# Modulation rows in pairs: two weight units scaled and added by ScalarE and VectorE before TensorE's sum over partitions

## The edit

The first four units stay as they were. Each later pair of units (n, n+1) is first reduced to one tile. ScalarE scales unit n in place by silu(c), one factor per partition (`scale_unit`). VectorE multiplies unit n+1 by its factors and adds the result into unit n's slot (`sum_units`). TensorE multiplies that sum with ones, once for the pair. Both slots are given back after this matmul. In addition `outputs(g)` is issued ahead of the second pair of units instead of behind it.

```diff
--- before.py
+++ after.py
@@ -250,6 +250,7 @@
     y_ps, y_sum, y_gated, ysq, yms, yrt, yn_ready = (c.sem(n) for n in ("y_ps", "y_sum", "y_gated", "ysq", "yms", "yrt", "yn_ready"))
     yT_ps, yT_sb, out_ps = c.sem("yT_ps"), c.sem("yT_sb"), c.sem("out_ps")
     ssd_dve, ssd_act = c.sem("ssd_dve"), c.sem("ssd_act")
+    pair_scaled, pair_summed = c.sem("pair_scaled"), c.sem("pair_summed")
 
     ident = c.cst[:, C_ID:C_ID + P]
     xn = b.yT[:].rearrange("p a t -> p (a t)").rearrange("p (q d) -> p q d", q=4)
@@ -355,6 +356,8 @@
 
         @block.tensor
         def _(pe):
+            all_ones = c.cst[:, C_ONE:C_ONE + 32].unsqueeze(1)
+
             def four(at, tile, k, start, stop):
 
                 for n in range(4):
@@ -363,10 +366,17 @@
 
             def units(n0):
 
+                if n0 >= FIRST_UNITS:
+                    r, k = n0 // KD, n0 % KD
+                    if k == 0:
+                        pe.wait_ge(ada_sb, r)
+                    pe.wait_ge(pair_summed, (n0 - FIRST_UNITS) // 2 + 1)
+                    four(all_ones, ring[n0 % RING], 0, k == 0, k == KD - 2).then_inc(unit_done, 2)
+                    return
                 for n in (n0, n0 + 1):
                     r, k = n // KD, n % KD
                     if k == 0:
-                        pe.wait_ge(ada_sb, r) if r else pe.wait_ge(row_sb, 1)
+                        pe.wait_ge(row_sb, 1)
                     pe.wait_ge(rest_landed[n % RING], 16 * (n // RING) + 16)
                     four(b.ones, ring[n % RING], k, k == 0, k == KD - 1).then_inc(unit_done, 1)
 
@@ -537,9 +547,9 @@
                 if g == 3:
                     pe.wait_ge(st_ready, g + 1)
                     columns(2, 2)
+                outputs(g)
                 if busy:
                     units(at + 2)
-                outputs(g)
                 if more:
                     proj(g + 1, 2)
                     proj(g + 1, 3)
@@ -581,6 +591,11 @@
                 if g:
                     act.wait_ge(y_gated, g)
                 signal(act, act.activation(b.zs.rearrange("p t n -> p (t n)"), bank(g, 4), ACT.Silu), z_ready, g + 1)
+
+            def scale_unit(n):
+
+                act.wait_ge(rest_landed[n % RING], 16 * (n // RING) + 16)
+                signal(act, act.activation(ring[n % RING], ring[n % RING], ACT.Copy, scale=b.scv[:, n % KD, 0:1]), pair_scaled, (n - FIRST_UNITS) // 2 + 1)
 
             act.wait_ge(cv_landed, 16)
             ch.link(act.activation(b.scv[:].rearrange("p k n -> p (k n)"), b.cv[:].rearrange("p k n -> p (k n)"), ACT.Silu))
@@ -622,9 +637,11 @@
             silu(0, 2)
             silu(0, 3)
             take_z(0)
+            scale_unit(FIRST_UNITS)
 
             for g in range(G):
                 more = g + 1 < G
+                at = FIRST_UNITS + 6 * g
                 act.wait_ge(tr_ps, 3 * g + 1)
                 for n in range(2):
                     signal(act, act.copy(b.xs[:, 2 * n:2 * n + 2, :].rearrange("p q n -> p (q n)"), pt[:, n, :]), tr_sb, 4 * g + n + 1)
@@ -638,8 +655,12 @@
                 if more:
                     take(g + 1, 0)
                     silu(g + 1, 0)
+                    if at < UNITS:
+                        scale_unit(at + 2)
                     take(g + 1, 1)
                     silu(g + 1, 1)
+                    if at < UNITS:
+                        scale_unit(at + 4)
                 act.wait_ge(y_gated, g + 1)
                 for t in range(TT):
                     ins = act.activation(b.ytmp[:, t, :], b.y[:, t, :], ACT.Square, accum_out=b.nrm[:, t:t + 1])
@@ -650,6 +671,8 @@
                 signal(act, act.activation(b.nrm[:, 2:4], b.nrm[:, 0:2], ACT.Sqrt), yrt, g + 1)
                 if more:
                     take(g + 1, 2)
+                    if at + 6 < UNITS:
+                        scale_unit(at + 6)
                     take(g + 1, 3)
                     silu(g + 1, 2)
                 act.wait_ge(yT_ps, g + 1)
@@ -706,6 +729,12 @@
                 ch.link(dve.tensor_tensor(b.arow[:], pa[:, 3, :], b.apar[:, 0, :], ALU.add))
                 one = c.vec[:, V_ONE + r:V_ONE + r + 1]
                 signal(dve, dve.scalar_tensor_tensor(out=b.arow[:], in0=b.arow[:], scalar=one, in1=b.apar[:, 1, :], op0=ALU.add, op1=ALU.mult), ada_sb, r + 1)
+
+            def sum_units(n):
+
+                dve.wait_ge(rest_landed[(n + 1) % RING], 16 * ((n + 1) // RING) + 16)
+                dve.wait_ge(pair_scaled, (n - FIRST_UNITS) // 2 + 1)
+                signal(dve, dve.scalar_tensor_tensor(out=ring[n % RING], in0=ring[(n + 1) % RING], scalar=b.scv[:, (n + 1) % KD, 0:1], in1=ring[n % RING], op0=ALU.mult, op1=ALU.add), pair_summed, (n - FIRST_UNITS) // 2 + 1)
 
             def take_columns(r, n):
 
@@ -770,10 +799,12 @@
             ch.link(dve.tensor_tensor(cols(b.uw), cols(b.uw), cols(b.dt), ALU.mult))
             taps(0, 3)
             exponents(0)
+            sum_units(FIRST_UNITS)
             dve.wait_ge(rows_landed, 16)
 
             for g in range(G):
                 more = g + 1 < G
+                at = FIRST_UNITS + 6 * g
                 dve.wait_ge(tr_sb, 4 * g + 2)
                 for u0, q0, q1, dr in ((0, 0, 3, 0), (3, 0, 2, 1)):
                     ch.post(dve.tensor_tensor(as_heads(b.xu[:, u0:u0 + q1 - q0, :]), as_heads(b.xs[:, q0:q1, :]), wide(heads(b.uw, dr, q0, q1, g), q1 - q0), ALU.mult))
@@ -809,6 +840,8 @@
                 y, yt = b.y[:], b.ytmp[:]
                 skip = c.rows[:, R_SD + R * g:R_SD + R * (g + 1)].unsqueeze(1).unsqueeze(3).broadcast_to([P, 2, R, PH])
                 ch.link(dve.tensor_tensor(as_heads(y), as_heads(b.xs[:, 2:4, :]), skip, ALU.mult))
+                if at < UNITS:
+                    sum_units(at + 2)
                 if more:
                     taps(g + 1, 1)
                 if g == 3:
@@ -826,6 +859,8 @@
                     finish_ada(0)
                 if g == 4:
                     finish_ada(3)
+                if at < UNITS:
+                    sum_units(at + 4)
                 dve.wait_ge(ysq, g + 1)
                 signal(dve, dve.tensor_scalar(b.nrm[:, 0:2], b.nrm[:, 0:2], 1.0 / GW, EPS, ALU.mult, ALU.add), yms, g + 1)
                 dve.wait_ge(yrt, g + 1)
@@ -839,6 +874,8 @@
                     taps(g + 1, 2)
                     taps(g + 1, 3)
                     exponents(g + 1)
+                if at + 6 < UNITS:
+                    sum_units(at + 6)
                 if g in (0, 4):
                     take_columns(0 if g == 0 else 3, 0)
 
```

## What the kernel has to compute

```python
silu_c = jax.nn.silu(c)                      # (1, 1024)
for i in range(DEPTH):                       # DEPTH = 2
    sh1, sc1, g1, sh2, sc2, g2 = jnp.split((silu_c @ ada_w[i] + ada_b[i])[:, None, :], 6, axis=-1)
    hl = rms_norm(x, norm_mix_pre[i]) * (1 + sc1) + sh1
    yl = mixer(hl)                           # i = 0: Mamba-2, 8 groups; i = 1: Conformer
    x = x + g1 * rms_norm(yl, norm_mix_post[i])
    hl = rms_norm(x, norm_ffn_pre[i]) * (1 + sc2) + sh2
    x = x + g2 * rms_norm(moe_ffn(hl), norm_ffn_post[i])
```

## Baseline

| what | value |
|---|---|
| time, median of 3 (lowest to highest) | 1664.55 us (1661.73 to 1668.31) |
| the profiled execution: time, span | 1661.83 us, 1660.0 us |
| TensorE busy in the span | 1510.5 us (91%) |
| VectorE busy in the span | 657.7 us (40%) |
| ScalarE busy in the span | 412.9 us (25%) |
| DMA queue q1, share of 16 engines | 77.7% |
| granted TensorE clock, 131 to 377 us | 1.00 |
| ScalarE busy from 131 to 172 us | 14.39 us |
| a unit's load, issue to landing, 100 to 180 us | median 16.2 us (into dn), 8.9 us (into gu) |

### Profiler output for the unedited kernel

The page is one execution under the profiler, slowest core; times in us unless marked ns, Lnnn a source line. Parts: engine busy times, 40 slices in busy tenths (PEclk is TensorE's granted clock), DMA queues, the critical chain, the costliest instruction groups (busy, mean ns, idle before and its releaser), DMA issues. The chain is left out here.

```text
span 1660.0 us, 19883 instructions
## 1 busy us (share of the span) xinstructions
PE 1510.5 (91%) x7586; PEld 791.4 (48%) x7586; DVE 657.7 (40%) x1311; ACT 412.9 (25%) x720; POOL 3.7 (0%) x6
## 2 busy tenths in 40 slices
PE   4999999999969799999999849986979999999994
PEld 2655556566444344444434318644534444443441
DVE  2677787778162122222222227625313222222222
ACT  3333333333031122222212211033112222221221
POOL 0000000000000000000000000000000000000000
PEclk9999999999989899999999979998989999999997
DMA  9666566745257799999999928308979999999993
GB/s 376 274 247 253 222 237 251 266 178 202 89 234 306 283 426 427 424 427 424 425 426 425 425 105 333 85 15 331 374 306 417 426 424 427 424 427 424 425 427 149
DMA packets 58201, 529.89 MB, mean 319 GB/s; under 512 B 6821, under 2 KB 10341, under 8 KB 15482
## 3 DMA queue, kind: packets, MB, share of 16 engines
q1 hardware_dynamic: 58106, 528.61, 77.7%
HBM read 526.45 MB, written 2.14 MB: 318 GB/s over the span
## 5 line engine op out<-in xcount | busy, mean ns | idle before, releaser
L1136 PE MATMUL pt<-gu,bc 128*32 128x512 f32 (+2 forms) x1408 | 296.6, 609 | 22.7 <-DMA gu<-in_gate_up 20.4
L388 PE MATMUL pa<-hT,gu 128*128 128x512 f32 (+1 forms) x512 | 198.3, 543 | 1.9 <-ACT hT L601 1.9
L1370 DVE TENSOR_REDUCE wsl<-pt 64x1 f32<-64x3 f32 (+2 forms) x128 | 20.2, 158 | 431.2 <-PE pt L1151 428.8
L1136 PEld LDWEIGHTS pt<-gu,bc 128*32 128x32 f32 (+2 forms) x1408 | 88.6, 127 | 183.3 <-issue 153.8
L1173 PE MATMUL pt<-dn,actT 128*64 128x512 f32 (+2 forms) x592 | 161.7, 600 | 0.0
L1388 DVE TENSOR_TENSOR ys<-pt,ys 128x512 fp32r<-128x512 f32 x108 | 74.7, 692 | 178.6 <-ACT ys L1230 178.6
L1136 PE MATMUL pt<-guy,bc 128*64 128x512 f32 (+2 forms) x320 | 141.3, 594 | 3.0 <-DMA guy<-in_gate_up 3.0
L1136 PE MATMUL pt<-gux,bc 128*64 128x512 f32 (+1 forms) x320 | 143.7, 600 | 0.0
L388 PEld LDWEIGHTS pa<-hT,gu 128*128 128x128 f32 x512 | 97.1, 191 | 91.2 <-issue 87.4
L1113 PE MATMUL pa<-ys,st 128*128 128x512 f32 x432 | 130.3, 424 | 2.9 <-DVE ys L1388 2.9
L1221 ACT ACTIVATE sg<-pt 128x256 f32<-128x256 f32 x54 | 20.7, 384 | 387.9 <-PE pt L1136 387.9
(11 more groups left out here) (335 smaller groups left out, 1718.2 us busy)
## 6 DMA issues: line engine op xcount, KB each, us to landing
gu<-in_gate_up SPq DMA_DIRECT2D x88, 2048.0 KB, 23.1
dn<-in_down SPq DMA_DIRECT2D x74, 1024.0 KB, 23.6
guy<-in_gate_up SPq DMA_DIRECT2D x20, 2048.0 KB, 22.4
gux<-in_gate_up SPq DMA_DIRECT2D x20, 2048.0 KB, 25.7
hT<-in_down SPq DMA_DIRECT2D x36, 1024.0 KB, 27.2
dn<-in_ada_rest SPq DMA_DIRECT2D x28, 1024.0 KB, 16.8
gu<-in_w_in SPq DMA_DIRECT2D x7, 3072.0 KB, 11.0
dny<-in_down SPq DMA_DIRECT2D x18, 1024.0 KB, 25.8
```

Source lines behind the costliest of these rows:

```text
L388: mm = pe.matmul(out[:, 0:2 * T - t0], w[:, k, :], c.hT[:, k, t0:2 * T], start=k == 0, stop=k == KD - 1)
L1136: mm = pe.matmul(pt[rows[i], 0, :], XT[:, k, rows[i]], m.gu[at % GU_SLOTS][:, 512 * k:512 * (k + 1)], start=k == 0, stop=k == KD - 1)
L1370: dve.tensor_reduce(m.wsl[rows, :], pieces[rows, i, :], AX.X, ALU.add).then_inc(wsl_ready, 1)
```

## Forecast, written ahead of the run

VectorE was to replace TensorE as the limit: 41.8 us with the sums, plus 1.6 and 1.7, about 45.2 us per group against 45.8. Six groups gain 3 to 4 us, giving 1661.0 us, range 1654 to 1667.

## Measured

New time over old: 1.0055, so slower.

The changed kernel takes 1672.03 us (median; 1670.72 to 1674.37) against 1662.74 us before in the same rounds. The ratio is 1.0055, with a 95% interval of 1.0044 to 1.0066: slower by about 9 us.

A forecast was written before the change was run, and what follows sets the result against it.

The forecast's parts named there:

- TensorE sets the pace before: State-space stage before the change: TensorE's spans follow almost without a gap, 45.8 us from one channel group to the next.
- saves 0.93 us per pair: TensorE in groups 0 to 5: one unit's worth left of each pair, 18 pairs save 16.7 us, 2.8 us per group.
- A sum costs VectorE about 2.35 us: VectorE's scaled add of 128x2048, estimated from smaller adds at 1.04 ns an element; three per group take 7.05 us.
- VectorE becomes the limit: Groups 0 to 5: VectorE needs about 45.2 us per group, so a group gains about 0.6 us and not 2.8.
- The forecast's own terms: VectorE per group: 41.8 us busy with the sums, 1.6 for gaps between instructions, 1.7 waiting for ScalarE's square root.
- VectorE's other waits: VectorE's waits for copies, exponential and outputs fill with sums; TensorE starts waiting ahead of turning y and the next group's transposes.
- The way to the other side: ScalarE-VectorE chain picks up a scaling or unit's landing, delaying a tap sum 1 to 2 us per group: 1672 us; slower 0.06.
- The range of 1654 to 1667 us: Whole kernel's time, around the predicted 1661.0 us; chance of staying within 0.5% was 0.81.

## Afterwards

### Why the prediction was wrong

**The main cause.** The change makes the kernel 9 us slower (ratio 1.0055, 1.0044 to 1.0066) because it delays one tiny copy of VectorE, `take_columns`, 0.17 us long, that TensorE's transposes of the next group wait for in groups 0 and 4. The copy is the last thing that VectorE does in such a group, and two of the new sums of 2.35 us stand ahead of it, so it starts at 132.00 us instead of 127.35. TensorE waits 5.1 us each time (0.56 before) and then loses 2.4 to 2.7 us more at a lower clock, 14.2 us in all. Without this the change would have gained a little: its pairs saved TensorE 15.7 us, and other new waits for VectorE took 9.1 of them back. With the row's transposes and the copy moved to an earlier place, and all else of the change kept, the wait was gone and the kernel took 1659.83 us, 0.9987 of the kernel before (0.9975 to 0.9999). With only the copy and one sum swapped it took 1663.51 us (1.0007). Extra work of 5.05 us in each of two groups of the old kernel took it to 1678.84 us (1.0108, 1.0089 to 1.0127) when it stood ahead of the copy, and to 1663.51 us (1.0009, 0.9996 to 1.0022) when it stood behind it.

**Point by point.**

- *TensorE sets the pace before, 45.8 us per group, and saves 0.93 us per pair.* Right, a little high. The first matmul of a pair and what follows it were 1.86 us apart before and are 0.99 us apart now, so a pair saves 0.87 us and 18 save 15.7, where 16.7 were forecast. With VectorE's sums left out and the copy early all of it came out: 15.8 us less in the six groups, 1647.65 us for the kernel.
- *A sum costs VectorE about 2.35 us, 7.05 us per group.* Right: 2.352 us in the trace. The Trainium skill, page "VectorE: DVE Perf Modes", section on the TRN2 errata, gives (N + 151) / 0.96 ns for a float32 add of two tensors, which is 2.29 us for 2048; the scaled add is 0.06 us above that.
- *VectorE becomes the limit at about 45.2 us a group and most of the gain is lost.* Right in kind, too good in size. (The forecast's own terms add up to 45.1.) With the row's transposes and the copy moved earlier a group took 45.8 us on average, from 43.9 us in groups 1 and 5 to 47.1 us in groups 0 and 4. The six groups gained 0.8 us, and the time 2 us (0.2 to 4.2 by the interval), where 3 to 4 were forecast. TensorE waited for the normalised y there, 7.6 us in all and up to 2.0 us at a time, because one sum and the wait for the square root are in series ahead of it, and some of its matmuls ran at the lower clock behind such waits.
- *VectorE's other waits (for the copies, the exponential, the outputs) fill up with the sums, so its load per group is all that TensorE feels.* This step failed. It used VectorE's idle time as a stock that any group can draw on. But the idle time that could take up a late end of the queue (the waits for the copies of xs and for the exponential) lies at the start of the next group, behind its transposes. Where the transposes themselves wait for VectorE's last instruction, as in groups 0 and 4, none of it can be used: the delay goes straight to TensorE, TensorE's delay to ScalarE's copies, and VectorE still idles behind its copy, 3.59 us for 2.72. The row of the trace that the prediction rested on had the warning on it, "[0.56 <-DVE adac L713]": the opening transposes already waited for this copy, so it had no slack at all. Its delay cost (5.11 - 0.56) us twice, 9.1 us, and the clock came on top. The forecast had gone as far as naming the next group's transposes as a place where TensorE would wait, but gave that no price beyond the average. The Trainium skill, page "PSUM — Partial Sum Buffer", section on engine and sequencer instructions, calls VectorE's queue strictly first in, first out; the trace agrees, as the copy of 0.17 us waited its turn though its data had been ready since 126.3 us.
- *The clock.* It had no place in the sum. Behind the two long waits it cost 5.1 us: the granted clock was 0.72 from 131 to 143 us, and from the transposes to the first pair group 1 took 11.47 us instead of 8.75 and group 5 11.18.
- *The way to the other side, 1672 us, with 0.06 for slower by over 0.5%.* The time is that of the result, the mechanism is not, so the match is luck. Meant was a tap sum that comes late in each group because of one of ScalarE's scalings or a late unit. But ScalarE waited for a unit once, for 0.2 us, the loss lay in two groups and not in each, and with ScalarE's scalings and the loads kept and only the sums left out the full gain came out.
- *The range of 1654 to 1667 us.* The result lies 5 us above it. It left no room for a wait that repeats in particular groups, though the old trace named one.

### What to carry to other kernels

When work moves to an engine that has idle time, ask where in its cycle the idle time lies, and whether the engine that sets the pace waits for something that stands behind the new work in its queue: a wait of half a microsecond in the old trace was an edge with no slack here, and what was put ahead of it was paid in full, and in part again in clock. Put short instructions that release the pacing engine ahead of long ones that do not; swapping the copy with a single sum was worth 8 us here. And look at the odd groups of a loop, not only at the typical one: four of six groups stayed within 0.5 us of what they had taken, and the two others decided.

### What the runs showed of the hardware that was not expected

The clock behind a wait of TensorE. Behind the waits of 5.1 and 5.6 us for the copy the opening transposes took 1.94 us instead of 1.06 in all four cases. Shorter waits were mixed. With the row's transposes and the copy moved early and the rest of the change kept, the four transposes of y behind a wait of 2.00 us in group 0 took 0.93 us and the projection after them 8.53 us instead of 7.07, with a granted clock of 0.54 from 118.5 to 122.0 us. The rows of that kernel (TensorE's timeline):

```profile
118.56 0.93 PE L462 MATMUL pt<-cst,y 128*128 128x128 f32 x4 [2.00 <-DVE y L869]
119.28 8.53 PE L402 MATMUL pa<-gu,hT 128*128 128x256 f32 x32
```

So this wait of 2.00 us cost about 3.7 us. But the changed kernel itself had longer waits at the same place and lost nothing behind them, neither in group 0 (2.45 us, then 0.66 and 7.07 us) nor in group 4:

```profile
306.64 0.66 PE L462 MATMUL pt<-cst,y 128*128 128x128 f32 x4 [2.82 <-DVE y L869]
307.14 7.07 PE L402 MATMUL pa<-gu,hT 128*128 128x256 f32 x32
```

With the copy and the third sum swapped, a wait of 2.44 us at this place was followed by 0.86 and 8.59 us. So among waits of 2 to 3 us the length alone does not tell whether the clock falls behind them; what does is open.
